# Two-layer hybrid encoder trunk: the second layer's RMSNorm moved into the first layer's output projection, and the neighbourhood-attention bias table exponentiated ahead of its use

## The edit

1. The norm phase runs for layer 0 only. For layer 1 the norm is done in layer 0's output projection: after a tile's store is issued, ScalarE squares and sums the output tile, two small activations make 1/rms, VectorE scales, TensorE transposes in eight pieces and ScalarE copies the result to `hdnT`. The loads of layer 1's weights are issued where they were, after the barrier behind the projection.
2. In neighbourhood attention each head's table is exponentiated in place by ScalarE after its load. The loop takes the exponential of the scores out of PSUM on ScalarE (one instruction over two banks, float32 out) and VectorE multiplies it by the table (bf16 out), in place of up to two adds and then the exponential. The score matmuls of iteration n+2 are now emitted ahead of the elementwise work of iteration n+1.

```diff
--- before.py
+++ after.py
@@ -380,7 +380,8 @@
         P.barrier()
         if "diff" in phases:
             pf_qkvg(c, l, "diff")
-        phase_hdn(c, l, xsrc)
+        if l == 0:
+            phase_hdn(c, l, xsrc)
         if "diff" in phases:
             P.barrier()
             phase_diff(c, l)
@@ -391,7 +392,7 @@
             P.barrier()
             phase_ssd(c, l)
         P.barrier()
-        fin = phase_out(c, l, xsrc, xdst)
+        fin = phase_out(c, l, xsrc, xdst, fuse_next=(l + 1 < n_layers))
         if l == n_layers - 1:
             finals = fin
     P.barrier()
@@ -867,9 +868,15 @@
     rr = [A.alloc([128, 2], F32) for _ in range(2)]
     t_rr = [T(), T()]
     its = [(hh, i) for hh in range(8) for i in range(NT)]
+    NI = len(its)
+    loaded = set()
 
     def load_tab(hh):
+        if hh in loaded or hh >= 8:
+            return
+        loaded.add(hh)
         P.op("sp", DMA(tab[hh % 2], c.na_tab[l, hh, :, :]), writes=[t_tab[hh % 2]])
+        P.op("act", ACT(tab[hh % 2], tab[hh % 2], AF.Exp), reads=[], writes=[t_tab[hh % 2]])
 
     def emit_S(n):
         hh, i = its[n]
@@ -881,52 +888,39 @@
             dstS = (S0 if bi < 4 else S1)[:, (bi % 4) * 128:(bi % 4 + 1) * 128]
             P.op("pe", MM(dstS, kT[pr, jb, kb * 128:(kb + 1) * 128], qT[pr, jb, i * 128:(i + 1) * 128]),
                  reads=[t_kT[kb], t_qT[i]], writes=[tS[bi // 4]])
-    def emit_add(n):
+
+    def emit_exp_mul(n):
         hh, i = its[n]
-        if i == 0:
-            load_tab_if_needed(hh)
-        tb_, t_tb_ = tab[hh % 2], t_tab[hh % 2]
         plan = NA_PLAN[i]
         nb = len(plan)
-        S0, S1 = ps[(n % 2) * 2], ps[(n % 2) * 2 + 1]
+        base = plan[0][1]
         tS = [tps[(n % 2) * 2], tps[(n % 2) * 2 + 1]]
+        Sboth = c.psall[:, (n % 2) * 1024:(n % 2) * 1024 + nb * 128]
         T_, t_T = Tb[n % 2], t_Tb[n % 2]
-        base = plan[0][1]
-        n0 = min(nb, 4)
-        P.op("dve", TT(T_[:, 0:n0 * 128], S0[:, 0:n0 * 128], tb_[:, base * 128:(base + n0) * 128], ALU.add),
-             reads=[tS[0], t_tb_], writes=[t_T])
-        if nb > 4:
-            P.op("dve", TT(T_[:, 512:640], S1[:, 0:128], tb_[:, (base + 4) * 128:(base + 5) * 128], ALU.add),
-                 reads=[tS[1], t_tb_], writes=[t_T])
-
-    loaded = set()
-
-    def load_tab_if_needed(hh):
-        if hh not in loaded:
-            loaded.add(hh)
-            load_tab(hh)
-    NI = len(its)
-    load_tab_if_needed(0)
+        P_, t_P = Pb[n % 3], t_Pb[n % 3]
+        P.op("act", ACT(T_[:, 0:nb * 128], Sboth, AF.Exp), reads=(tS if nb > 4 else tS[0:1]), writes=[t_T])
+        P.op("dve", TT(P_[:, 0:nb * 128], T_[:, 0:nb * 128], tab[hh % 2][:, base * 128:(base + nb) * 128], ALU.mult),
+             reads=[t_T, t_tab[hh % 2]], writes=[t_P])
+
+    load_tab(0)
     emit_S(0)
-    emit_add(0)
     if NI > 1:
         emit_S(1)
+    emit_exp_mul(0)
     for n, (hh, i) in enumerate(its):
-        if i == 2 and hh + 1 < 8:
-            load_tab_if_needed(hh + 1)
+        if i == 2:
+            load_tab(hh + 1)
         plan = NA_PLAN[i]
         nb = len(plan)
         Ob, t_Ob = ps[4 + n % 2], tps[4 + n % 2]
-        T_, t_T = Tb[n % 2], t_Tb[n % 2]
         P_, t_P = Pb[n % 3], t_Pb[n % 3]
-        P.op("act", ACT(P_[:, 0:nb * 128], T_[:, 0:nb * 128], AF.Exp), reads=[t_T], writes=[t_P])
         for bi, (kb, cls) in enumerate(plan):
             P.op("pe", MM(Ob[:, 0:65], P_[:, bi * 128:(bi + 1) * 128], V[:, kb, hh, :], start=(bi == 0), stop=(bi == nb - 1)),
                  reads=[t_P, t_V[kb]], writes=[t_Ob])
-        if n + 1 < NI:
-            emit_add(n + 1)
         if n + 2 < NI:
             emit_S(n + 2)
+        if n + 1 < NI:
+            emit_exp_mul(n + 1)
         r_, t_r = rr[n % 2], t_rr[n % 2]
         P.op("dve", RECIP(r_[:, 0:1], Ob[:, 64:65]), reads=[t_Ob], writes=[t_r])
         P.op("dve", STT(Y[:, i, hh * 64:(hh + 1) * 64], Ob[:, 0:64], r_[:, 0:1], G[:, i, hh * 64:(hh + 1) * 64], ALU.mult, ALU.mult),
@@ -1296,9 +1290,19 @@
     A.release(m)
 
 
-def phase_out(c, l, xsrc, xdst):
+def phase_out(c, l, xsrc, xdst, fuse_next=False):
     P, A = c.P, c.A
     m = A.mark()
+    if fuse_next:
+        nwb = A.alloc([128, DM], F32)
+        t_nwb = T()
+        P.op("sp", DMA(nwb, c.norm_w[l + 1:l + 2, :].partition_broadcast(128)), writes=[t_nwb])
+        sqj = A.alloc([128, DM], F32)
+        t_sqj = T()
+        ssx = A.alloc([128, NT], F32)
+        t_ssx = [T() for _ in range(NT)]
+        hb = [A.alloc([128, DM], BF16) for _ in range(2)]
+        t_hb = [T(), T()]
     Wo = c.Wo
     tWo = pf_out(c, l, [0, 1, 2, 3])
     yt = [A.alloc([128, 16, 512], BF16) for _ in range(2)]
@@ -1336,6 +1340,17 @@
             P.op("dve", TT(ot[b][:, n * 512:(n + 1) * 512], bank, xt[tt % 3][:, n * 512:(n + 1) * 512], ALU.add),
                  reads=[tb, t_xt[tt % 3]], writes=[t_ot[b]])
         fin.append(P.op("sp", DMA(xdst[tok, :], ot[b]), reads=[t_ot[b]]))
+        if fuse_next:
+            s1 = ssx[:, tt:tt + 1]
+            P.op("act", ACT(sqj, ot[b], AF.Square, accum_out=s1), reads=[t_ot[b]], writes=[t_sqj, t_ssx[tt]])
+            P.op("act", ACT(s1, s1, AF.Ln, scale=1.0 / DM, bias=c.epsc), reads=[t_ssx[tt], c.t_eps], writes=[t_ssx[tt]])
+            P.op("act", ACT(s1, s1, AF.Exp, scale=-0.5), reads=[t_ssx[tt]], writes=[t_ssx[tt]])
+            P.op("dve", STT(hb[b], ot[b], s1, nwb, ALU.mult, ALU.mult), reads=[t_ot[b], t_ssx[tt], t_nwb], writes=[t_hb[b]])
+            for k in range(8):
+                P.op("pe", TR(c.psb[:, k * 128:(k + 1) * 128], hb[b][:, k * 128:(k + 1) * 128], c.ident),
+                     reads=[t_hb[b], c.t_ident], writes=[c.tpsb[0]])
+            P.op("act", ACT(c.hdnT[:, :, tok], c.psb[:, :].rearrange("p (k t) -> p k t", t=128), AF.Copy),
+                 reads=[c.tpsb[0]], writes=[c.t_hdnT[tt]])
     A.release(m)
     return fin
```

## The program it belongs to

```python
def _rmsnorm(x, w):
    y = xf * lax.rsqrt(jnp.mean(xf * xf, axis=-1, keepdims=True) + EPS)
    return (y * w.astype(jnp.float32)).astype(x.dtype)

# neighbourhood attention: 8 heads of 64, a 32 x 64 grid of tokens, a window of 8 rows x 16 columns
    s = jnp.einsum('bhrqd,bhrjkd->bhrqjk', qg, kb).astype(jnp.float32)
    ...
    s = jnp.where(col_ok[:, None, :], s + bias[None], -jnp.inf)
    p = jax.nn.softmax(s.reshape(s.shape[:4] + (kh * GRID_W,)), axis=-1).reshape(s.shape)
    o = jnp.einsum('bhrqjk,bhrjkd->bhrqd', p.astype(vb.dtype), vb)
    ...
    return o * jax.nn.silu(g)

    for i in range(DEPTH):                       # DEPTH = 2
        hdn = _rmsnorm(x, norm_w[i])
        u = jnp.einsum('bld,de->ble', hdn, w_in[i].astype(hdn.dtype))
        y_ssd, y_diff, y_na = ...                # three branches on slices of u
        y = jnp.concatenate([y_ssd, y_diff, y_na], axis=-1)
        x = x + jnp.einsum('ble,ed->bld', y, w_out[i].astype(y.dtype))
```

## Baseline

| | |
|---|---|
| time, median of 2 runs | 4363.27 us (4355.94 to 4370.6) |
| the profiled execution: its own time | 4313.16 us |
| its span, slowest core | 4311.5 us (cores 4287.8 to 4311.5) |
| busy: PE, DVE, ACT, POOL | 2445.6, 1902.3, 1927.8, 720.2 us (57%, 44%, 45%, 17%) |
| granted TensorE clock, mean of the core | 0.742 |

### Its profile

The page is one execution under the profiler, slowest core; times in us unless marked ns, Lnnn a source line. Parts: engine busy times, 40 slices in busy tenths (PEclk is TensorE's granted clock), DMA queues, the critical chain, the costliest instruction groups (busy, mean ns, idle before and its releaser), DMA issues.

```text
span 4311.5 us, 56205 instructions; the slowest of 8 cores (4287.8 to 4311.5 us)
## 1 busy us (share of the span) xinstructions
PE 2445.6 (57%) x16848; PEld 1306.1 (30%) x16848; DVE 1902.3 (44%) x3747; ACT 1927.8 (45%) x2869; POOL 720.2 (17%) x656
## 2 busy tenths in 40 slices
PE   1665556585647346443916655565856573464439
PEld 1223333333434123221412233333334441231214
DVE  1453332366721663564124533323567216635631
ACT  3235566444423465464032355664444235644640
POOL 0120000000000652453001200000000006525520
PEclk9887888795558568666957878887955585686669
DMA  5002000004111442234550020000041113522455
GB/s 124 13 1 42 6 5 6 5 1 91 52 34 18 99 121 50 85 108 121 190 127 13 1 42 5 6 6 5 1 91 52 34 20 107 114 46 86 112 138 173
DMA packets 187440, 253.38 MB, mean 59 GB/s; under 512 B 70524, under 2 KB 150396, under 8 KB 185096
## 3 DMA queue, kind: packets, MB, share of 16 engines
q1 hardware_dynamic: 135080, 213.99, 17.1%
q0 software_dynamic: 52064, 35.79, 6.3%
HBM read 234.66 MB, written 50.86 MB: 66 GB/s over the span
## 4 chain that ended last, share of the span: by engine, by line
PE 30%; ACT 24%; DVE 20%; issue 16%; DMA 5%; POOL 4%; DVEq 1%; ACTq 1%; SPq 0%; POOLq 0%
PE psall L233 20%; ACT arena L209 19%; DVE arena L213 11%; PE psall L232 8%; ACT L209 4%; POOL arena L213 4%; DVE arena L227 3%; DVE arena L223 2%; DVE arena L245 2%; PE psall L237 2%; DVE arena L249 1%; DMA arena<-yT 1%; DVE arena L218 1%; DVEq L173 1%; DMA arena<-csT_d 1%
## 5 line engine op out<-in xcount | busy, mean ns | idle before, releaser
L233 PE MATMUL psall<-arena 128*128 128x512 bf16 (+3 forms) x8280 | 1815.9, 384 | 1002.7 <-ACT arena L209 652.8
L209 ACT ACTIVATE arena<-arena 128x8 f32<-128x8 f32 (+10 forms) x1472 | 880.2, 603 | 1578.1 <-DVE arena L213 492.4
L233 PEld LDWEIGHTS psall<-arena 128*128 128x128 bf16 (+1 forms) x8280 | 734.9, 111 | 1864.4 <-issue 1424.9
L209 ACT ACTIVATE arena<-psall 128x1024 bf16<-128x1024 f32 (+5 forms) x940 | 767.9, 842 | 558.9 <-PE psall L233 376.6
L213 DVE TENSOR_TENSOR arena<-arena 128x512 f32<-128x512 f32 (+6 forms) x936 | 703.2, 752 | 557.2 <-ACT arena L209 259.9
L232 PE MATMUL psall<-arena 128*128 128x129 bf16 (+4 forms) x7232 | 582.2, 234 | 423.0 <-ACT arena L209 355.6
L213 DVE TENSOR_TENSOR arena<-psall,arena 128x512 f32<-128x512 f32 (+2 forms) x914 | 495.7, 548 | 717.5 <-PE psall L233 296.9
L213 POOL TENSOR_TENSOR arena<-arena 128x512 bf16<-128x512 f32 (+2 forms) x568 | 665.8, 1184 | 856.5 <-DVE arena L213 795.7
L232 PEld LDWEIGHTS psall<-arena 128*128 128x128 bf16 (+1 forms) x7232 | 469.0, 111 | 631.9 <-issue 628.3
L227 DVE COPY arena<-psall 128x512 bf16<-128x512 bf16 (+3 forms) x386 | 199.4, 541 | 506.2 <-PE psall L232 436.5
L237 PE MATMUL psall<-arena 128*128 128x128 bf16 (+1 forms) x1336 | 154.6, 269 | 435.4 <-DVE arena L223 189.4
(11 more groups left out here) (8 smaller groups left out, 70.2 us busy)
## 6 DMA issues: line engine op xcount, KB each, us to landing
arena<-csT_d SPq DMA_DIRECT2D x64, 1024.0 KB, 7.1
arena<-x SPq DMA_DIRECT2D x64, 512.0 KB, 5.2
arena<-na_tab SPq DMA_DIRECT2D x16, 1344.0 KB, 7.9
arena<-w_in POOLq DMA_DIRECT2D x20, 1024.0 KB, 11.5
yT<-arena SPq DMA_DIRECT2D x128, 128.0 KB, 1.9
arena<-yT SPq DMA_DIRECT2D x8, 2048.0 KB, 25.0
arena<-w_out POOLq DMA_DIRECT2D x8, 1024.0 KB, 27.1
sf_d<-arena SPq DMA_DIRECT2D x64, 128.0 KB, 1.7
```

What stands on the lines that cost most here:

```text
L209: return lambda e: e.activation(out=out, in_=in_, func=func, **kw)
L233: return lambda e: e.matmul(out, lhsT, rhs, start=start, stop=stop)
```

## Timing with the edit

New time over old: 1.0116, so slower.

| | before | after |
|---|---|---|
| time, median | 4335.54 us (4308.41 to 4385.92, 10 runs) | 4363.52 us (4361.41 to 4408.12, 11 runs) |
| ratio to before | | 1.0116 (95% interval 1.0071 to 1.016) |
| profiled span, slowest core | 4311.5 us | 4367.1 us |

The kernel became slower by 1.2%, about 50 us. The medians in the table, 28 us apart, are over all runs, while the ratio leaves out slow executions, in which the cores of one die show a lower granted clock. Part of that is the starting point: the median of before over ten runs lies 28 us under that of the first two, from which the forecast started.

What follows compares the result with a forecast made beforehand. It took layer 0's output projection as bound by TensorE and the neighbourhood loop by waits over two iterations. Terms +84 + 30 - 44 + 42 = +112 us, set at +92: 4455 us, range 4375 to 4525.

Steps and rivals of the forecast that it cites:

- starting point: Whole kernel: the time before the change, 4363 us from its first two runs, to which +92 us was added.
- +84 us of waiting and transposes: Layer 0's output projection: TensorE stands still about 4.2 us and transposes 1 us a tile, 16 tiles, +84 us.
- +30 us of clock: Layer 0's output projection: a lower granted clock costs the matmuls about 2 us a tile, +30 us (0 to +110).
- The norm phase gives back 44 us: Layer 1's norm phase: its 100 us go, but 56 us stay for layer 1's weight loads, gain 44 us.
- Neighbourhood attention costs +42 us: Both neighbourhood loops: shorter iterations give -22 us a layer, seven table stalls cost +43, net +21 a layer, +42.
- The hedge from +112 to +92 us: Whole forecast: the sum +112 us lowered to +92, since the loop may gain more than allowed.
- The rival of no change: Loop drops to VectorE's 1.28 us (-60 us a layer), projection clock holds: about 4365 to 4370; within 2% had chance 0.43.

## Afterwards

### Why the forecast had the direction right and the size wrong

The main cause of the slowdown is the order of TensorE's queue in the output projection. The transposes of a tile's norm stand right behind that tile's matmuls and ahead of the next tile's, so TensorE waited 4.37 us a tile for add, square, rsqrt and scaling, and then ran for some 3 us at a granted clock of 0.50: 13.57 us a tile in place of 7.33 on average. The projection took 247 us in place of 144. The norm phase that went gave back only 62 us, since the loads of the next layer's weights had run beneath it. With the same norm fused in the same place, but its transposes issued behind the next tile's matmuls, the projection took 154 us and the kernel 0.9877 of before, in place of 1.0116. With the fused norm alone, without the change in neighbourhood attention, it took 1.0107.

The forecast added up four terms to +112 us and was then set at +92, where about +50 was measured. Point by point:

- **The fused norm costs +84 us of waiting and transposes, +30 us of clock.** Right in mechanism, a little large: the projection grew by 103 us, where the two terms make 114 (16 times 5.2 are 83, not 84). The waits came to 70.5 us, 4.4 a tile, and the forecast had 4.2. TensorE was busy for 147.2 us in place of 117.3, and these 29.9 us are the transposes and the clock together: about 9 us for the transposes (0.4 to 0.8 a tile, and not 1) and about 21 for the clock, 1.3 us a tile on the 7.33 of before, where 2 was forecast. Against a tile at the full clock, 6.90 us, the loss is 1.7 us, but the kernel before did not have the full clock all the time either. The first matmul came 27.3 us after the first load in place of 22.7, with one more load, the norm's weights, ahead in the queue. These 4.6 us were not in the sum, and that this load is their cause is not shown. The stretch behind the last matmul or transpose became 2 us shorter.
- **The norm phase gives back 44 us, 100 less 56 for the weights.** Mis-sized: 62 us. The step took the four weight loads at the pace they had in the old trace, where the fourth was issued 43.8 us after the first and took 12 more. The change also takes away the norm phase's loads of x, and the four then needed 37.8 us in all, and 36.4 with the transposes issued a tile later. That the traffic of x had slowed them is argued from the traces (11.9 us for a load beside it, 9.0 without); no run put it back alone.
- **Neighbourhood attention costs +42 us.** This step failed, and it is the largest error. In the trace of the whole change the two loops grew by 5.7 and 2.3 us, and with that part of the change alone the kernel took 1.0001 of before (0.9947 to 1.0054). Both halves of the mechanism were there: an iteration fell by 0.23 us on average (16 of them from 26.5 to 22.8 us, where no table is prepared), where 0.17 was forecast, and a table that had to be waited for cost 5.3 us in layer 0 and 4.7 in layer 1, where 6 was (the exponential itself took 2.44 us for 2.7). The first of the seven did not wait (its load had been issued with that of head 0), which the sum missed. Worked out for layer 0: six tables at 5.3, one at 1.4 and a start that came 1.5 us later are 35 us, and the iterations gave back 8 x 3.7 = 29.6 us, which leaves 5 to 6. The forecast had 43 (its own seven times 6 are 42) and 22. The term was a small difference of two large ones: in layer 0 the cost was put about a quarter too high and the gain a quarter too low, and over both layers the term came out five times too large.
- **The hedge from +112 to +92 us** went the right way, for the reason that it named (the loop gains more), and not far enough. The rival of no change, with a loop down at VectorE's 1.28 us an iteration and a clock that holds, was wrong in both: 22.8 / 16 = 1.43 us without the tables, and 0.50 behind the waits.
- **The starting point of 4363 us** came from two runs. The median of before was 4335.5 us over ten runs and 4319.2 over 31, and the profiled execution had taken 4313.2. As a difference, the range was +12 to +162 us, and +50 lies inside it. As a time, 4363.5 lies under 4375, and both the neighbourhood term and the starting point have brought it there.

Within neighbourhood attention, moving the exponential of the table from tile 2 to tile 8 of a head, with its load left where it was, took 19.4 and 20.6 us off the two loops, and that kernel ran at 0.9908 of before. So the new form of the loop is worth about 1%, and the wait for the load in ScalarE's queue took it all away. In each half of the change one detail of order decides whether it gains. No run puts both right together, so what they give in sum is not measured.

### What to carry to other kernels

When a chain through other engines is fused behind an in-order engine's work and comes back to that engine, issue the returning instructions one iteration later; price the fusion by the chain's latency per iteration (4.4 us here) and not by the work, and look at the clock behind each wait. Put an instruction that needs a DMA as late in its engine's queue as its consumer allows, apart from the load's issue. Before a phase is counted as saved, ask what ran beneath it, and ask too what else that hidden work was sharing the DMA engines with.

### What was not expected of the hardware

That the clock fell again in every tile was not in the rows of before, where TensorE had no waits between the projection's tiles. In the kernel after TensorE ran at a granted clock of 1.00 up to the end of a tile's matmuls, stood still for 4.4 us, and at the latest 1 us after it had gone on the clock was at 0.50, in all 15 tiles behind such a wait. The fall can come after the wait that goes before it: in the stretch shown the clock is 1.00 while TensorE stands still and 0.50 while it works. And the added work, 19 us of VectorE and 41 us of ScalarE, ran beside the matmuls at nearly no price once the order was right: 7.07 us for 32 matmuls with it, 6.90 without.
